# Experts' head of a decoder layer: the low part of the first up weights on GpSimd in place of VectorE

## The diff under test

The subtract that makes `w_lo` of the first up weights is issued by GpSimd between its second and third gather. VectorE leaves it out at its old place, waits for it there and raises `s_lo` for it. TensorE's first up product waits for the new semaphore.

```diff
-        s_hi, s_lo = sm("hi"), sm("lo")
+        s_hi, s_lo, s_first_up = sm("hi"), sm("lo"), sm("firstup")
...
                 for n in range(AT_ONCE):
+                    if n == 2:
+                        pool.wait_ge(s_hi, WEIGHT_PLACE[UP, 0] + 1)
+                        nc.gpsimd.tensor_tensor(one_pass(w_lo[:, UP, :]), raw[:, WEIGHT_PLACE[UP, 0], :], w_hi[:, UP, :],
+                                                ALU.subtract).then_inc(s_first_up, 1)
                     early_gather(n)
...
                 for n in range(AT_ONCE, EARLY):
                     early_id(n)
-                weight_lo(UP, 0)
+                dve.wait_ge(s_first_up, 1)
+                dve.sem_inc(s_lo, 1)
                 weight_lo(GATE, 1)
...
                 def up(n):
-                    pe.wait_ge(s_lo, WEIGHT_PLACE[UP, n] + 1)
+                    if n == 0:
+                        pe.wait_ge(s_first_up, 1)
+                    else:
+                        pe.wait_ge(s_lo, WEIGHT_PLACE[UP, n] + 1)
```

## The computation

```python
def _decoder_layer(x, ...):
    xn = _rms_norm(x, norm1_w)
    u = xn @ w_in
    ...                                   # attention and state-space branches
    h = x + merged @ w_out
    hn = _rms_norm(h, norm2_w).reshape(b * L, D_MODEL)
    h = h + _hier_moe(hn, w_rc, b_rc, w_rf, b_rf, w_eg, w_eu, w_ed).reshape(b, L, D_MODEL)

def _hier_moe(x, ...):
    ...                                   # router: group, two experts, gates, sorted lists
    def run_block(args):
        xb, e = args
        hb = jax.nn.silu(xb @ w_eg[e]) * (xb @ w_eu[e])
        return hb @ w_ed[e]
    ...
```

## Where the time went without the edit

| | |
|---|---|
| median of three runs | 2068.75 us |
| the profiled execution: its time / its span | 2065.49 us / 2063.8 us |
| busy share TensorE / VectorE / ScalarE / GpSimd | 89% / 59% / 40% / 20% |
| VectorE `w_lo` subtracts | 96, 424.2 us, 4421 ns each |
| ScalarE `w_hi` casts | 96, 348.6 us, 3633 ns each |
| granted TensorE clock, 1410 to 1420 / 1420 to 1430 / 1430 to 1500 us | 0.84 / 0.60 / 1.00 |
| TensorE busy from 1500 to 1900 us | 400.0 of 400 us |
| DMA in that stretch | 405 GB/s |

### One profiled run, no edit

The page is one execution under the profiler, slowest core; times in us unless marked ns, Lnnn a source line. Parts: engine busy times, 40 slices in busy tenths (PEclk is TensorE's granted clock), DMA queues, the critical chain, the costliest instruction groups (busy, mean ns, idle before and its releaser), DMA issues. The chain is left out here.

```text
span 2063.8 us, 31040 instructions
## 1 busy us (share of the span) xinstructions
PE 1833.3 (89%) x12587; PEld 1606.6 (78%) x12587; DVE 1213.7 (59%) x1278; ACT 826.5 (40%) x1182; POOL 402.5 (20%) x387
## 2 busy tenths in 40 slices
PE   7999999989996999899786999956999999999970
PEld 7899999988875898777556998745888888888860
DVE  5344334416665430578645445338989888889856
ACT  5211111113333241233225212224777777777744
POOL 0000000035551230322230000004621111111103
PEclk9999999999998999999967999977999999999995
DMA  7345445354434966755445324346999999999967
GB/s 240 135 159 167 157 155 174 132 187 144 135 112 139 236 169 169 234 175 179 145 146 168 119 83 168 128 164 254 410 406 404 407 403 403 406 403 408 406 251 275
DMA packets 202336, 472.44 MB, mean 229 GB/s; under 512 B 34565, under 2 KB 160165, under 8 KB 189136
## 3 DMA queue, kind: packets, MB, share of 16 engines
q1 hardware_dynamic: 140272, 321.78, 44.1%
q0 software_dynamic: 16720, 73.60, 10.6%
q10 hardware_dynamic: 45200, 75.06, 9.8%
HBM read 375.47 MB, written 121.93 MB: 241 GB/s over the span
## 5 line engine op out<-in xcount | busy, mean ns | idle before, releaser
L2892 DVE TENSOR_TENSOR k_w_lo<-expert_raw,k_w_hi 128x4096 fp32r<-128x4096 f32 x96 | 424.2, 4421 | 60.9 <-ACT k_w_hi L2834 60.9
L2834 ACT CAST k_w_hi<-expert_raw 128x4096 fp32r<-128x4096 f32 x96 | 348.6, 3633 | 107.0 <-PE k_pu L74 67.6
L72 PE MATMUL a_acc<-a_w_hi,x_hi 128*128 128x256 f32 x648 | 186.1, 287 | 0.3 <-DVE x_lo L231 0.3
L73 PE MATMUL a_acc<-a_w_lo,x_hi 128*128 128x256 f32 x648 | 184.2, 284 | 0.0
L74 PE MATMUL a_acc<-a_w_hi,x_lo 128*128 128x256 f32 x648 | 184.2, 284 | 0.0
L72 PEld LDWEIGHTS a_acc<-a_w_hi,x_hi 128*128 128x128 f32 x648 | 125.2, 193 | 0.6 <-DVE x_lo L231 0.5
L73 PEld LDWEIGHTS a_acc<-a_w_lo,x_hi 128*128 128x128 f32 x648 | 125.2, 193 | 0.0
L74 PEld LDWEIGHTS a_acc<-a_w_hi,x_lo 128*128 128x128 f32 x648 | 125.1, 193 | 0.0
L72 PE MATMUL k_pu<-k_w_hi,k_x_hi 128*128 128x512 f32 x256 | 105.2, 411 | 8.1 <-DVE k_w_lo L2892 8.1
L344 ACT COPY m_T<-a_acc 128x256 f32<-128x256 f32 x81 | 30.1, 372 | 187.9 <-PE a_acc L74 186.9
L72 PE MATMUL k_pg<-k_w_hi,k_x_hi 128*128 128x512 f32 x256 | 102.2, 399 | 2.6 <-DVE k_x_lo L2897 2.6
(11 more groups left out here) (486 smaller groups left out, 4741.5 us busy)
## 6 DMA issues: line engine op xcount, KB each, us to landing
expert_raw<-in_w_expert_gate SPq DMA_DIRECT2D x32, 2048.0 KB, 10.3
expert_raw<-in_w_expert_up SPq DMA_DIRECT2D x32, 2048.0 KB, 11.7
expert_raw<-in_w_expert_down SPq DMA_DIRECT2D x32, 2048.0 KB, 11.3
m_T<-in_cache_kv_w SPq DMA_DIRECT2D x72, 256.0 KB, 4.3
scratch_o_moe<-k_out ACTq DMA_DIRECT2D x32, 512.0 KB, 11.2
a_w<-in_w_in SPq DMA_DIRECT2D x15, 1024.0 KB, 7.1
scratch_u_tm<-m_T ACTq DMA_DIRECT2D x81, 128.0 KB, 2.2
scratch_o_moe<-e_zeros POOLq DMA_DIRECT2D x8, 1024.0 KB, 5.5
```

Of the source, the lines that this page charges most:

```text
L72: nc.tensor.matmul(out, one_pass(a_hi), one_pass(b_hi), start=(i == 0), stop=False)
L73: nc.tensor.matmul(out, one_pass(a_hi), one_pass(b_lo), start=False, stop=False)
L2834: nc.scalar.copy(one_pass(w_hi[:, at, :]), raw[:, c % NRAW, :]).then_inc(s_hi, 1)
L2892: nc.vector.tensor_tensor(one_pass(w_lo[:, at, :]), raw[:, c % NRAW, :], w_hi[:, at, :], ALU.subtract).then_inc(s_lo, 1)
```

## A guess before measuring

In the experts' head TensorE waits for VectorE, and the second up product's start sets the end. Saved VectorE time against standing still and a late load moved it from 1439.4 to 1442.6, +3.2 us: 2072 us, range 2063 to 2079.

## Measured

New time over old: 1.0025, so close to no change.

The change takes 2074.12 us, the median of eight runs (2071.35 to 2078.5), against 2068.98 us for the kernel before in eight runs: a ratio of 1.0025 with a 95% interval of 1.0016 to 1.0035, so 5.1 us slower. The profiled execution took 2072.82 us, its span is 2071.2 us. Of the 7.4 us between the two spans 1.9 lie ahead of the stage: GpSimd's first instruction of the experts' stage starts at 1376.49 us before and at 1378.40 after. It is at 1400.90 us before and at 1403.01 after.

What follows compares the result with a forecast made beforehand.

Steps and rivals of the forecast that it cites:

- within 0.2%: Whole kernel: the case that the time stays within 0.2% of the kernel before; chance 0.42.
- slower: Whole kernel: the case that the change makes it slower; chance 0.40.
- the subtract would come first and VectorE would wait: Experts' head: GpSimd's subtract runs from about 1400.5 to 1409.3, 8.5 to 9.5 us, and VectorE stands still.
- gate product, slots and indices would come 8.5 us late: Experts' head: first gate product, slots and early indices some 8.5 us late, indices ending near 1427.2 instead of 1418.64.
- the first up product would no longer wait: Experts' head: 4.4 us saved on VectorE, no wait there, second gate starting near 1432.7 instead of 1431.3.
- the load of the second up weights would become the wait: Load issued near 1427.3, landed 1434.5, then 3.6 us cast and 4.4 us w_lo: second up product +3.2 us.
- what moves the second up product moves the end: From the second up product at 1439.42 on, TensorE hardly waits, so a shift of that start shifts the end.
- The other side: VectorE's first-gate w_lo precedes GpSimd's subtract; second up product some 5 us earlier, 2063.5 us; chance of faster 0.18.

## Review

### Why the prediction was right

**The main cause.** GpSimd's subtract of two SBUF tiles ran for 8.83 us, and VectorE stood still behind it: an addition of one column took 8.21 us instead of 0.16. With GpSimd writing as long or longer in the same place but reading no SBUF, the addition took 0.16 us again and the kernel 2069.58 us, as before (ratio 1.0002, interval 0.9991 to 1.0012), where the change takes 2074.12 us. With the subtract made by both engines, so that GpSimd's took nothing off VectorE, the kernel lost 9.0 us. In the change the delay went on like this: slots and lists of tokens came 8.0 us late, and with them the load of the second up weights; the second up product started 4.3 us late, the first block's result came 5.7 us late, and the 27th was still 5.7 us late.

**Point by point.** The prediction was 2072 us, 3.2 over before; measured are 5.1. Instants here are counted from the start of the addition that stood still, which serves the third list of tokens. The range of 2063 to 2079 us held both signs, and "within 0.2%" had a little more chance than "slower": what was right is the mechanism and the sign of the sum, more than the range shows.

- That the subtract would come first and VectorE would wait: it started 0.66 us before VectorE's addition. It took 8.83 us, forecast were 8.5 to 9.5, scaled from 2.38 us for a quarter of the columns.
- That gate product, slots and indices would come 8.5 us late: the first gate product and the load that waits for slots and indices both came 8.04 us later.
- That the first up product would no longer wait, so that the second gate product started only 1.4 us late: the first up product started without a wait, and the second gate product came 31.9 us behind the addition, before the change 30.1, so 1.8 us late. (The prediction read its start before the change from a cast of ScalarE at 1431.28; the product itself started at 1431.02.) The gain on VectorE does show, and it is smaller than the loss.
- That the load of the second up weights would become the wait: it did, and ScalarE stood idle 5.73 us for it. Its size was off. The prediction put 7.2 us from issue to landing, worked out from the stage's 405 GB/s and 2 us of latency; measured are 8.8 us, and the trace before has 8.9 for the same load. Before the change these weights had landed 3.6 us before their cast could start; 8.04 us less that slack are 4.4, and the second up product came 4.3 us later instead of 3.2. This is the term that was mis-sized, 1.6 us too short, and a row of the trace before would have given it; the standing still was put 0.5 us too long.
- That what moves the second up product moves the end: it held, as TensorE hardly waits behind it, but TensorE's clock was left out of the sum. In the second up product some eight matmuls ran 0.43 us apart instead of 0.23, between 1446.67 and 1450.08 us, at a granted clock of 0.50 (1.2 of 2.4 GHz) and after an idle time of 2.19 us; the first block's result came 5.7 us late, 1.4 more than the product's start.

**The other side.** The forecast named as the strongest way to a gain that VectorE's `w_lo` of the first gate weights gets in ahead of the subtract, for 2063.5 us. With the subtract told to wait for VectorE's first `w_lo`, the first gate product kept its time, but VectorE's comparisons for the next three lists then stood still, 11.81 us instead of 3.89, and the kernel took 2075.31 us. That alternative had overlooked the comparisons: they read two SBUF tiles too, so the subtract costs wherever it meets such work ahead of the slots.

**What stays open.** That the loss reaches the end through the late load of the second up weights is shown for the head only. With that load issued early, in exchange for the load of the first down weights, the first result came 1.7 us late instead of 5.7, but later weights landed late in its place, and the time stayed at 2075.49 us. Why the clock fell where it did was not tested either.

### What to carry to other kernels

Before work is given to GpSimd because it idles, look whether it reads SBUF while VectorE has operations with two SBUF inputs: here they did not run side by side, and a VectorE operation of one column waited 8 us for a long GpSimd one. Price such a move by GpSimd's duration on VectorE's path (8.8 us here for 4.4 saved), and look in the trace for a small VectorE operation that is far longer than its twins. A load that waits for a late result is sized by the issue-to-landing time of the same load in the trace (8.9 us here), not by bytes over bandwidth (7.2).

### What the runs showed of the hardware

The standing still goes both ways, and small operations are not spared. GpSimd's gather after its subtract took 4.88 us, against 0.96 for the one before: VectorE's `w_lo` ran from 1411.36 to 1415.78 us beside it. The trace of the kernel before has the same: VectorE made two `w_lo` from 1418.64 to 1427.39 us, and a scatter of GpSimd that began beside them took 4.13 us, one behind them 0.97.

```profile
1419.83 4.13 POOL L2784 DMA_INDIRECT scratch_ids<-k_tokens,slots  x1 [0.30 <-issue]
...
1428.55 0.97 POOL L2784 DMA_INDIRECT scratch_ids<-k_tokens,slots  x1 [0.30 <-issue]
```

And memsets on GpSimd in place of the subtract, which read nothing, let VectorE's operations with two SBUF inputs pass, but in one place held up a `tensor_scalar` of 32 columns for 1.45 us. The Trainium skill, "SBUF — State Buffer", section "Who interferes with whom", names `tensor_scalar` among the operations that can take the shared ports, and says that an operation with two SBUF inputs does not contend with a GpSimd instruction that only writes. The trace with the memsets agrees with both: 1.69 us against 0.24 for the `tensor_scalar`, 0.16 for the addition as before.
